# Final norm of a decoder layer: tiles normed without the last expert job's addition, that job's rows afterwards

**Trace summary.** The page is one execution under the profiler, slowest core; times in us unless marked ns, Lnnn a source line. Parts: engine busy times, 40 slices in busy tenths (PEclk is TensorE's granted clock), DMA queues, the critical chain, the costliest instruction groups (busy, mean ns, idle before and its releaser), DMA issues.

```text
span 2749.3 us, 44366 instructions
## 1 busy us (share of the span) xinstructions
PE 2600.0 (95%) x15012; PEld 2148.4 (78%) x15013; DVE 1562.4 (57%) x2785; ACT 1122.2 (41%) x1823; POOL 316.2 (11%) x327
## 2 busy tenths in 40 slices
PE   7899988988999898999999999999999999999994
PEld 3356655556888555788888999999999999999994
DVE  5554536676222136777777888884454454455444
ACT  2043424444111123555555676663333333333333
POOL 1000000000000123211111111111112112112210
PEclk9999989999999997999999999999999999999997
DMA  5000010002111541976666778889999999999994
GB/s 145 0 10 5 16 32 16 1 1 67 50 50 42 186 109 54 310 249 214 214 214 214 244 229 263 265 248 301 351 339 342 342 341 341 344 342 337 343 347 157
DMA packets 424948, 527.42 MB, mean 192 GB/s; under 512 B 28100, under 2 KB 334792, under 8 KB 424840
## 3 DMA queue, kind: packets, MB, share of 16 engines
q1 hardware_dynamic: 403800, 464.31, 51.8%
q0 software_dynamic: 20032, 62.11, 9.7%
q10 hardware_dynamic: 1040, 0.00, 0.0%
HBM read 482.23 MB, written 44.14 MB: 191 GB/s over the span
## 4 chain that ended last, share of the span: by engine, by line
PE 58%; DMA 1%; DVE 0%; issue 0%; ACT 0%; SPq 0%; POOLq 0%; POOL 0%; ACTq 0%; DVEq 0%
PE banks L2060 22%; PE banks L2121 17%; PE banks L2072 12%; PE banks L2073 7%; PE banks L2044 1%; DMA arena<-acc_rows 0%; DMA acc_rows<-arena,rows 0%; DVE parts L2328 0%; DVE parts L2311 0%; SPq L1979 0%; DVE arena L2472 0%; ACT arena L2300 0%; ACT parts L2202 0%; ACT arena L2263 0%; POOLq L2005 0%
## 5 line engine op out<-in xcount | busy, mean ns | idle before, releaser
L2060 PEld LDWEIGHTS banks<-arena,arena 128*128 128x128 f32 x5376 | 603.5, 192 | 1.6
L2060 PE MATMUL banks<-arena,arena 128*128 128x128 f32 x5376 | 603.6, 275 | 0.0
L2072 PE MATMUL banks<-parts 128*128 128x512 f32 (+1 forms) x1536 | 499.0, 369 | 6.7 <-issue 6.7
L2121 PE MATMUL banks<-parts 128*128 128x512 f32 x2064 | 479.4, 391 | 0.0
L2121 PEld LDWEIGHTS banks<-parts 128*128 128x128 f32 x2064 | 384.1, 188 | 78.6
L2073 PE MATMUL banks<-parts 128*128 128x256 f32 x1536 | 430.8, 280 | 0.0
L2324 DVE TENSOR_TENSOR parts<-arena,parts 128x1024 fp32r<-128x1024 f32 x264 | 314.4, 1222 | 57.4 <-ACT parts L2195 57.2
L2072 PEld LDWEIGHTS banks<-parts 128*128 128x128 f32 x1536 | 289.7, 189 | 43.5 <-issue 7.1
L2073 PEld LDWEIGHTS banks<-parts 128*128 128x128 f32 x1536 | 290.4, 189 | 0.4
L2357 DVE TENSOR_SCALAR arena<-banks,arena 128x128 f32<-128x128 f32 x336 | 102.0, 345 | 317.4 <-PE banks L2060 313.7
L2328 DVE TENSOR_TENSOR parts<-arena,parts 128x1024 fp32r<-128x1024 f32 x192 | 233.6, 1222 | 84.4 <-ACT parts L2202 82.2
(11 more groups left out here) (326 smaller groups left out, 3364.7 us busy)
## 6 DMA issues: line engine op xcount, KB each, us to landing
arena<-in_w SPq DMA_DIRECT2D x264, 1024.0 KB, 7.8
arena<-in_w SPq DMA_DIRECT2D x66, 2048.0 KB, 12.8
arena<-in_x SPq DMA_DIRECT2D x16, 512.0 KB, 8.1
merge_raw<-in_w_in SPq DMA_DIRECT2D x32, 256.0 KB, 2.9
arena<-in_w_in SPq DMA_DIRECT2D x11, 512.0 KB, 5.7
h_rows<-arena POOLq DMA_DIRECT2D x10, 512.0 KB, 7.7
acc_rows<-arena SPq DMA_DIRECT2D x8, 512.0 KB
arena<-acc_rows SPq DMA_DIRECT2D x8, 512.0 KB, 7.1
```

The source lines that it names most:

```text
L2060: last = nc.tensor.matmul(bank(g, 2 * (c % 2) + s)[:, a * JOB:a * JOB + P], w1[c][:, s, k, a * P:(a + 1) * P], xt[:, k, 0:P], start=(k == ...
L2072: nc.tensor.matmul(sums[:, :, 0:rows], first_part[p][:, 0, k, :], x_both[:, :, k, 0:rows], start=(k == 0), stop=(k == KT - 1))
L2121: last = nc.tensor.matmul(bank(g, 2 * c + h), x[:, f, h * P:(h + 1) * P], second_part(q, wide)[:, y, a, :], start=(f == 0 and x is act_hi ...
```

**Timings so far.**

| what | value |
|---|---|
| median of 3 runs | 2748.66 us (2747.94 to 2750.78) |
| profiled execution, its own time | 2751.68 us |
| profiled execution, its span | 2749.3 us |
| TensorE busy | 2600.0 us, 95% |
| VectorE busy | 1562.4 us, 57% |
| ScalarE busy | 1122.2 us, 41% |
| GpSimd busy | 316.2 us, 11% |
| chain that ended last, TensorE's share | 58% |
| jobs run (GpSimd's copies at L2029) | 33 |

**Reference program.**

```
    x = x + moe_ffn(rmsnorm(x, norm_ffn), w_router, b_router, w1, b1, w2, b2)   # top 4 of 32 experts, summed per token
    ...
    return rmsnorm(x, norm_final)

def rmsnorm(x, g):
    y = x * lax.rsqrt(jnp.mean(x * x, axis=-1, keepdims=True) + NORM_EPS)
    return y * g
```

**Change tried.** The sync engine loads the tiles once the scatter before the last has landed and the last job's rows no longer need the weights' place. GpSimd starts each scatter only after a semaphore of the sync engine; for the last one it is raised when all eight tiles have landed. The gain is loaded after that. The eight tiles are normed and stored as they are. After the last scatter GpSimd gathers that job's 256 rows (those of a short list are spare rows from 1024 on) from the accumulator, ScalarE and VectorE norm them, and once all tiles are stored GpSimd scatters them to the output, spare rows left out.

```diff
--- before.py
+++ after.py
@@ -1905,6 +1905,7 @@
         self.rows_in, self.rows_seen = g.x_in, 32
         self.stored, self.rooted, self.gain_in = g.sem("final_stored"), g.sem("final_rooted"), g.sem("final_gain")
         self.squared, self.inverted, self.normed = g.squared, g.inverted, g.normed
+        self.late_x, self.late_y, self.scatter_free = tiled(g, ACT_T, JH, D), tiled(g, XT, JH, D), g.sem("final_scatter_free")
 
 
 def stage_experts(g, io):
@@ -1961,6 +1962,7 @@
             total = sp.value_load(g.total[0:1, 0:1], min_val=EXPERTS, max_val=JOBS)
             with sp.Fori(1, JOBS) as n:
                 with sp.If(total > n):
+                    sp.sem_inc(end.scatter_free, 1)
                     expert = sp.value_load(g.job_expert[0:1, bass.ds(n, 1)], min_val=0, max_val=EXPERTS - 1)
                     for c in range(6):
 
@@ -1973,10 +1975,13 @@
                     sp.nop()
 
             sp.wait_ge(x_turned, 4 * total + 4)
-            sp.dma_start(end.gain, io.norm_final.partition_broadcast(P)).then_inc(end.gain_in, 16)
-            sp.wait_ge(scattered, 32 * total + 16 * TT)
+            sp.wait_ge(scattered, 32 * total + (16 * TT - 32))
             for t in range(TT):
                 sp.dma_start(end.x[:, t, :], io.acc[t * P:(t + 1) * P, :]).then_inc(end.rows_in[t // 2], 16)
+            for rows_in in end.rows_in:
+                sp.wait_ge(rows_in, end.rows_seen + 32)
+            sp.sem_inc(end.scatter_free, 1)
+            sp.dma_start(end.gain, io.norm_final.partition_broadcast(P)).then_inc(end.gain_in, 16)
             for t in range(TT):
                 sp.wait_ge(end.normed, TT + t + 1)
                 sp.dma_start(io.out[0, t * P:(t + 1) * P, :], end.y[:, t, :]).then_inc(end.stored, 16)
@@ -2029,12 +2034,26 @@
                     nc.gpsimd.tensor_copy(rows_out, ent.bitcast(I32)[:, bass.ds(n, 1), :, 0]).then_inc(rows_known, 1)
                     pool.wait_ge(rows_known, 2 * n + 3)
                     pool.sem_inc(g.carried, 1)
+                    pool.wait_ge(end.scatter_free, n + 1)
+                    pool.sem_inc(g.carried, 1)
                     by_halves(n, scatter)
                     pool.wait_ge(scattered, 32 * n + (16 * TT + 32))
                     pool.sem_inc(yg_free, 1)
                 with pool.Else():
                     pool.nop()
             pool.wait_ge(ent_in, 16 * total + 32)
+            pool.sem_inc(g.carried, 1)
+            for h in range(JH):
+                pool.indirect_dma_start(out=end.late_x[:, h, :], out_offset=None, in_=io.acc,
+                                        in_offset=bass.IndirectOffsetOnAxis(ap=rows_out[:, h:h + 1], axis=0),
+                                        bounds_check=ROWS - 1, oob_is_err=True).then_inc(gathered, 16)
+            pool.wait_ge(end.stored, 16 * TT)
+            for h in range(JH):
+                pool.wait_ge(end.normed, 2 * TT + h + 1)
+                pool.indirect_dma_start(out=io.out[0], out_offset=bass.IndirectOffsetOnAxis(ap=rows_out[:, h:h + 1], axis=0),
+                                        in_=end.late_y[:, h, :], in_offset=None,
+                                        bounds_check=SEQ - 1, oob_is_err=False).then_inc(scattered, 16)
+            pool.wait_ge(scattered, 32 * total + (16 * TT + 32))
 
         @block.tensor
         def _(pe):
@@ -2295,11 +2314,18 @@
                     act.nop()
 
             nc.scalar.activation(g.stat[:, 24:25], g.eps[:, 0:1], ACT.Sqrt).then_inc(end.rooted, 1)
+            def root_of(n, t, x, junk):
+                nc.scalar.activation(junk, x, ACT.Square, accum_out=end.total[:, t:t + 1]).then_inc(end.squared, 1)
+                act.wait_ge(end.squared, TT + n + 1)
+                nc.scalar.activation(end.root[:, t:t + 1], end.total[:, t:t + 1], ACT.Sqrt, scale=1.0 / D, bias=g.eps[:, 0:1]).then_inc(end.rooted, 1)
+
             for t in range(TT):
                 act.wait_ge(end.rows_in[t // 2], end.rows_seen + 32)
-                nc.scalar.activation(end.y[:, t, :], end.x[:, t, :], ACT.Square, accum_out=end.total[:, t:t + 1]).then_inc(end.squared, 1)
-                act.wait_ge(end.squared, TT + t + 1)
-                nc.scalar.activation(end.root[:, t:t + 1], end.total[:, t:t + 1], ACT.Sqrt, scale=1.0 / D, bias=g.eps[:, 0:1]).then_inc(end.rooted, 1)
+                root_of(t, t, end.x[:, t, :], end.y[:, t, :])
+            act.wait_ge(gathered, 32 * total + 64)
+            act.wait_ge(end.inverted, 2 * TT)
+            for h in range(JH):
+                root_of(TT + h, h, end.late_x[:, h, :], end.late_y[:, h, :])
 
         @block.vector
         def _(dve):
@@ -2465,12 +2491,19 @@
                     dve.nop()
 
             dve.wait_ge(end.gain_in, 16)
+            def scaled(n, t, x, y):
+                dve.wait_ge(end.rooted, n + 2)
+                nc.vector.reciprocal(end.inv[:, t:t + 1], end.root[:, t:t + 1]).then_inc(end.inverted, 1)
+                dve.wait_ge(end.inverted, TT + n + 1)
+                nc.vector.scalar_tensor_tensor(out=y, in0=x, scalar=end.inv[:, t:t + 1], in1=end.gain,
+                                               op0=ALU.mult, op1=ALU.mult).then_inc(end.normed, 1)
+
             for t in range(TT):
-                dve.wait_ge(end.rooted, t + 2)
-                nc.vector.reciprocal(end.inv[:, t:t + 1], end.root[:, t:t + 1]).then_inc(end.inverted, 1)
-                dve.wait_ge(end.inverted, TT + t + 1)
-                nc.vector.scalar_tensor_tensor(out=end.y[:, t, :], in0=end.x[:, t, :], scalar=end.inv[:, t:t + 1], in1=end.gain,
-                                               op0=ALU.mult, op1=ALU.mult).then_inc(end.normed, 1)
+                scaled(t, t, end.x[:, t, :], end.y[:, t, :])
+            dve.wait_ge(end.normed, 2 * TT)
+            for h in range(JH):
+                scaled(TT + h, h, end.late_x[:, h, :], end.late_y[:, h, :])
+
 
 
 def program(nc, io):
```

**Forecast.** Only the tail after TensorE's end was taken to change: six microseconds won by early stores, eight lost to one more scatter, nearly nothing in all. Forecast 2751 us, range 2745 to 2758.

**After the run.** The edit hardly moved the run time (+0.26%).

The changed kernel takes 2756.66 us in the median of 11 runs (2752.42 to 2760.96), the kernel before 2748.71 us in 11 runs beside it. The ratio is 1.0026, with a 95% interval of 1.0019 to 1.0034: it is slower, by 7 to 8 us.

A forecast was written before the change was run, and what follows sets the result against it.

The forecast's parts named there:

- the likeliest case: Whole kernel: an end at 2751 us, nearly no difference; within 0.2% was given a chance of 0.60.
- Six microseconds won by the early stores: Tail: with tiles loaded early, norms run from about 2725 to 2737, six microseconds earlier, and stores end near 2743.
- Eight lost to one more scatter: Tail behind the stores: late gather, norms and scatter to the output end the kernel at 2751, eight microseconds lost.
- The empty rounds: Job loops' end: ScalarE's 15 stay ahead of the norms; GpSimd's 15, estimated at 8 us, precede the late gather.
- The named way to a slower end: Tail: gather and stores delay each other on full DMA engines, GpSimd's empty rounds cost more than ScalarE's; end near 2757.
- The last scatter's wait for the loads: Last job's scatter: it must wait for the early loads, starts about a microsecond late and lands near 2725.

**Why the prediction was right and where it was not.**

The measured 2756.66 us lie within the predicted 2745 to 2758 us, and the direction, nothing won and a little lost, was named. But the likeliest case was 2751 us and no difference, and a loss of over 0.2% had a chance of 0.30; the kernel is slower by 0.26%, and the reasons are sizes that were set too small. That the range held is in part luck: the gain was set too small as well, and with six microseconds won, as predicted, in place of 8.7 the time would by this sum have been near 2759 us, outside the range.

**The main cause.** Loading, norming and storing the tiles without the last job does pay: with that half of the change alone the tail, from ScalarE's last write-out to the end, is 25.6 us against 34.3 us before, and the time falls by 0.3% (0.18 to 0.41%). The second trip of the last job's rows (their gather from the accumulator, norm and scatter to the output) takes all of it back and more: with it the tail is 42.2 us, so it costs 16.6 us. By the traces, and up to rounding, these are 4.1 us by which the gather, among the stores, lands later than the stores do without it (29.3 us after the write-out against 25.2), 3.1 us until the first half is normed, 5.6 us until the scatter to the output has landed, and 4.1 us until GpSimd has left the stage, in place of 0.4 us after the stores. Of the 256 rows only 30 were the last job's, all in the first half; the norms waited for both halves, and the second half of the gather landed 2.8 us after the first. What the trip costs without its second half was not run.

**"Six microseconds won by the early stores."** The mechanism was right: the norms start behind the 15 empty rounds of ScalarE's job loop, and ran at the predicted times within 1 us. The size was off: 8.7 us were won, measured without the second trip. The prediction had the stores land 6 us after the last norm; with no loads and no gather beside them they landed 2.7 us after it (2734.86 and 2737.5 in the run with the early loads alone).

**"Eight lost to one more scatter."** This is the term that failed: 16.6 us, twice as much. (To be set beside the prediction, times of the changed kernel have 2.9 us added here, so that ScalarE's last write-out ends as in the kernel before.)

- The gather was given about 5.5 us of landing, and took 8.3 us from the issue of its second half. With ScalarE's and VectorE's empty rounds taken out, so that the stores were nearly over, its second half took 5.1 us: the delay is mainly the stores'.
- The scatter to the output was thought to start near 2744 us. It started at 2749.6, since it stands behind the late norms and another 1.8 us of issue, and the late norms stand behind the delayed gather.
- The end was put 4.9 us after the start of the scatter's second half. The scatter landed in 2.1 us, but the end came after 6.3 us. When GpSimd ends last, its leaving of the stage is on the path: its DRAIN of 3.41 us was not in the sum. That such a DRAIN costs time once GpSimd is last was shown in the kernel before: with one more wait that made GpSimd the last to leave, the kernel ended 8.0 us after the stores had landed, with a DRAIN of 7.20 us, instead of 0.4 us; the tail grew from 34.3 to 40.9 us and the time by 0.25% (0.14 to 0.36%).

**The empty rounds.** The prediction saw that GpSimd's 15 empty rounds come before the gather and gave them 8 us; they took 7.0. They are no full explanation. With GpSimd's taken out the tail fell by 3.4 us only, as the stores were then waited for. With ScalarE's and VectorE's taken out as well, the tail was 36.2 us, and the kernel still 0.14% (0.05 to 0.24%) slower than the one before. From the last scatter's landing to the end it then needed 25.9 us; the kernel before needs 25.4 for loading, norming and storing everything.

**The named way to a slower end.** The prediction put it near 2757 us, if gather and stores hold each other up and GpSimd's empty rounds cost more than ScalarE's. The first came true: the gather landed late, and the stores landed 29.5 us after the write-out where they took 25.2 without the second trip. The second did not: GpSimd's 15 rounds took 7.0 us and ScalarE's 8.4. The DRAIN was in no account, so that the number agrees is luck.

**The last scatter's wait for the loads.** About 1 us was predicted; GpSimd started that scatter 1.9 us later after its row copy than before (3.61 against 1.71 us).

**What to carry to other kernels.**

A late correction of a few rows is a trip of its own, with a gather, a norm and a scatter that follow one another; here, even with the empty rounds taken out, it was as long as the trip of all rows in the kernel before, which it was to take off the path (25.9 against 25.4 us), so weigh the two trips from end to end and not by their bytes. Ask which engine ends last and what it still has to do when it leaves: a DRAIN of GpSimd that was hidden behind other engines' work is on the path once GpSimd is last. And if a transfer is moved earlier, look at what else then uses the DMA engines: among the early stores the gather took 8.0 us instead of 4.8, and the stores were done 4.3 us later than without the second trip.

**What was not expected of the hardware.**

GpSimd's DRAIN at the end of the stage is long and not the same in all kernels: 7.20 us in the kernel before, in that kernel with GpSimd leaving last, and in the changed one without the second trip (7.21 in the kernel before without empty rounds); 3.41 us in each of the four with the second trip. It doesn't hang on transfers under way: it took 7.20 us with the last transfer of GpSimd landed 24.7 us before. Why it is shorter behind the second trip was not found out. The Trainium skill's page "VectorE: DVE Perf Modes", section "The DRAIN you can't avoid", speaks of DRAINs of about 12 ns on all five engines from the preamble and postamble. The DRAINs here stand at a line of the kernel itself: the sync engine's takes 0.01 us too, but GpSimd's 3.41 or 7.20 us, so that figure is not to be carried over to them.

An empty round of a loop costs 0.56 us on ScalarE (8.36 us for 15, gone with 33 rounds) and 0.47 us on GpSimd (7.0 for 15). Ahead of the scatter to the output GpSimd spends 1.82 us of issue, in all four kernels that have it, where 0.54 to 0.55 us stand ahead of the other gathers and scatters in the tail; what it is was not looked into.
